# Regrouping the modulation products of a three-times-run feed-forward block

## The chip, the cores and the metric

The kernel runs on one core of one Trainium2 chip. The metric is the device time of one execution in microseconds (us).

## The reference

The program is a two-layer trunk over 512 latent tokens and 256 context tokens of width 1024. Each layer has a feed-forward half-step, a mixer (four head groups), and a second feed-forward half-step, all in float32. Every half-step is scaled and shifted by modulation vectors that come from a conditioning vector:

```
m  = split(silu(c) @ w_mod[l] + b_mod[l], 9)
h  = h + 0.5 * m[2] * swiglu(modulate(rms_norm(h), m[0], m[1]), w_gu[l], w_down[l])
...
swiglu(h): gate, up = split(h @ w_gu); return (silu(gate) * up) @ w_down
```

What matters here is that `w_mod` (1024 x 9216 for each layer) is multiplied with two vectors (latent and context conditioning), and that these products are worked out beside the feed-forward of another step, some blocks of 128 columns at a time.

## The kernel before, in words

Each engine has its own program, and semaphores tie them. `ffn_seven` is the feed-forward block for all 768 tokens; it runs three times (layer 0 first and second half-step, layer 1 first half-step), in the stretches that begin at about 47, 1250 and 1776 us. TensorE (PE) takes each float32 product as three products of high and low parts. ScalarE (ACT) makes the high parts of weights, VectorE (DVE) the low parts (`*_lo_made`), and DVE also adds up partial products, makes the gated product and adds the residual.

The hidden width is cut into 22 blocks `n`, and these into groups of sizes `SIZES` = (4, 2, 4, 4, 4, 4), which begin at `FIRST` = (0, 4, 6, 10, 14, 18). Blocks 0 to 3 (`PLAIN`) are done as plain gate and up products, the others as seven smaller products (`gate_up`, L1543). After each group `j` comes its way down: eight output tiles `t` = 0 to 7 (PE in `down`, L1570; DVE in `way_down`). On DVE, `add_down(j, t)` (L1335) waits for tile t of PE and adds it to `h`. PE's tile t from 4 on waits for `add_down(j, t - 4)`, whose bank it takes, and for the low part of its weights: tile 7 waits for the low part "7" (`down_lo_made(dve, j, "7")`, L928), which DVE makes in its turn at t = 3. PE's last k of a tile in a group waits for `ring_lo_made` (L1329), the low part of the last block's gated product.

The modulation products are `mod_product(n)` on DVE, n = 0 to 23 in each `ffn_seven`: two passes over a loaded tile of 128 x 1024 (L1276). They all share ONE buffer, `w_mod[0]`. SyncE (SP) fills it by `load_mod(n)` (L280), and that load waits for `mod_used`, the end of product n - 1. After each fourth product (n = 3, 7, 11, ...) two small additions of the bias follow (`mod_biased`, L301), with waits. The table `mods_of` says at which block or way down a product stands; the code of each engine reads it. On DVE the product stands in the program's own order, so whatever stands behind it waits while it waits for its load.

SP issues in the order of its program too: weights (`load`, L966) and modulation tiles from one queue, each after the wait that says that its buffer is free. DVE's part for blocks 0 to 3 ends in `scaled(n, 1)` (L1402), which empties the bank of the up product; PE's tile 1 of way down 0 waits for `scaled(3, 1)`.

Before, product 6 stands at block 3, 7 in way down 0, 8 at block 4, 9 at block 6, 10 to 13 in way down 2 at t = 0, 2, 4, 6; 14 at block 10, 15 to 18 in way down 3; 19 at block 14, 20 to 23 in way down 4, in the same places.

Of the kernel before, what the change touches and what calls it, by code (L numbers as in the profile page):

```python
# [23 lines left out]
KD = D_MODEL // P  # L24
# [48 lines left out]
def build_trunk(nc, A):  # L73
    with ExitStack() as ctx:
# [60 lines left out]
        w_mod = [tmp("w_mod_one", [P, D_MODEL]), w_mod_two]  # L135
# [654 lines left out]
        def ffn_seven(l, which, following, mod_plan, fresh, nxt):  # L790
# [6 lines left out]
            LAST = len(SIZES) - 1  # L797
# [5 lines left out]
            def last_of(n):  # L803
                return n + 1 == N or GROUP_OF[n + 1] != GROUP_OF[n]
# [32 lines left out]
            RAWS = len(raw_at[0])  # L837

            mods_of = {n: (2 * n, 2 * n + 1) for n in range(PLAIN)}
            mods_of[PLAIN - 1] = (6,)  # L840
            mods_of["down", 0] = (7,)
            count = 8
            for j in (1, 2, 3, 4):
                mods_of[FIRST[j]] = (count,)
                mods_of["down", j] = tuple(range(count + 1, count + (5 if j > 1 else 1)))
                count += 1 + len(mods_of["down", j])
            MODS = 24
            assert count == MODS

            def order_of(n):  # L850
                return FIRST_ORDER if n == PLAIN else range(7)
# [109 lines left out]
            with nc.Block() as block:  # L961
                @block.sync
                def _(sp):

                    def load(s, src):
                        sp.dma_start(raw[s][:, 0:KD * P], src).then_inc(raw_loaded[s].sem, 16)  # L966

                    def load_mod(n):
                        mod_load(sp, ml, 0, mj0 + n, n)

                    def gate_raw_free(n):
                        if n == 0:
                            sp.wait_ge(lo_ready[0].sem, lo_ready[0].at(1))
                            return
                        lo_there(sp, "gate", n)
                        for p in (3, 4, 5) if n >= PLAIN else ():
                            sp.wait_ge(*sum_at(p, n))

                    def up_raw_free(n):
                        if n < PLAIN:  # L980
                            lo_there(sp, "up", n)
                            return
                        for p in (2, 3, 4):
                            sp.wait_ge(*sum_at(p, n))
                        lo_there(sp, 6, n)

                    for j, z in enumerate(SIZES):
                        for n in range(FIRST[j], FIRST[j] + z):
                            mods = mods_of.get(n, ())
                            gate_raw_free(n)  # L990
                            load(0, DOWN[j, 0] if last_of(n) else A["wgu"][l, which, 2 * n + 2])
                            for m in mods[:1]:
                                load_mod(m)
                            up_raw_free(n)
                            load(1, DOWN[j, 1] if last_of(n) else A["wgu"][l, which, 2 * n + 3])
                            for m in mods[1:]:
                                load_mod(m)
                        if z == 4:
                            lo_there(sp, j, "01")
                            load(0, DOWN[j, 2])  # L1000
                            lo_there(sp, j, "2")
                            lo_there(sp, j, "3")
                            load(1, DOWN[j, 3])
                        n = FIRST[j] + z
                        srcs = following if j == LAST else [A["wgu"][l, which, 2 * n + s] for s in range(2)]
                        freed_by = (("4", "5"), ("6", "7")) if z == 4 else (("01", "45"), ("23", "67"))
                        mods = mods_of.get(("down", j), ())
                        for m in mods[:1]:
                            load_mod(m)
                        for s, src in enumerate(srcs):  # L1010
                            for unit in freed_by[s]:
                                lo_there(sp, j, unit)
                            load(s, src)
                            for m in mods[1:2] if s == 0 else mods[2:]:
                                load_mod(m)

                @block.gpsimd
# [193 lines left out]
                def _(dve):  # L1211
# [59 lines left out]
                    def mod_product(n):  # L1271

                        dve.wait_ge(mod_loaded[0].sem, mod_loaded[0].at(16 * (n + 1)))
                        dve.wait_ge(mod_used[0].sem, mod_used[0].at(n))
                        for w in range(2):
                            mm = dve.scalar_tensor_tensor(out=w_mod[0][:, :] if w else mod_waste[n >= 2 * PLAIN - 1][:, :], in0=w_mod[0][:, :],  # L1276
                                                          scalar=1.0, in1=cond_rows[:, w, :], op0=ALU.mult, op1=ALU.mult,
                                                          accum_out=mod_all[:, ml, w, mj0 + n:mj0 + n + 1])
                        mm.then_inc(mod_used[0].sem, 1)
                        if n % 4 == 3:  # L1280
                            mod_biased(dve, ml, mj0 + n - 3, mj0 + n + 1, (n + 1,))
                            dve.wait_ge(mod_ready.sem, mod_ready.at(n // 4 + 1))
# [62 lines left out]
                    def way_down(j):  # L1345
                        z, n = SIZES[j], FIRST[j] + SIZES[j]
                        mods = mods_of.get(("down", j), ())
                        for unit in ("3", "4", "5") if z == 4 else ():
                            down_lo_made(dve, j, unit)
                        if j == LAST:  # L1350
                            norm_gains(dve, *nxt[0:3], 1)
                            shifts_lo(dve, nxt[0], nxt[2], nxt[3], 1, nxt[4])
                        if j == 0:
                            quarter_lo(0)
                        for m in mods if j == 0 else ():
                            mod_product(m)
                        for t in range(KD):
                            if j == LAST and t == 7:
                                gained_lo(dve, 6, nxt[3], hn_hi_ready.at(KD + 1 + 8), nxt[4])
                            if j < LAST and t == 7:  # L1360
                                (slot_lo_made if z == 4 else weight_sum)(dve, 5 if z == 4 else 4, n)
                            add_down(j, t)
                            if j == 0 and t == 1:
                                quarter_lo(1)
                            if z == 4 and t == 1:
                                down_lo_made(dve, j, "6")
                            if j < LAST and t == (2 if z == 4 else 0):
                                gate_lo_made(n)
                            for m in mods[t // 2:t // 2 + 1] if j and t % 2 == 0 else ():
                                mod_product(m)  # L1370
                            if j == 0 and t == 2:
                                second_sum()
                                quarter_lo(4)
                            if z == 4 and t == 3:
                                down_lo_made(dve, j, "7")
                            if j == 0 and t == 3:
                                fourth_sum()
                                quarter_lo(5)
                            for kind, p in (NEXT_4 if z == 4 else NEXT_2).get(t, ()) if j < LAST else ():
                                kind(dve, p, n)  # L1380
                            if j == LAST and t == 5:
                                whole_lo(2)
                            if j == LAST and 0 < t < 7:
                                gained_lo(dve, t - 1, nxt[3], hn_hi_ready.at(KD + 1 + t + 1), nxt[4])
                        if j == 0:
                            quarter_lo(3)
                            quarter_lo(6)
# [12 lines left out]
                    def scaled(n, s):  # L1400
                        dve.wait_ge(*product_at(n, ("gate", "up")[s]))
                        dve.tensor_tensor((gate, glu)[s][:, 0:NTX], plain_ps(n, s), rstd[:, 0:NTX], ALU.mult).then_inc(combined.sem, 1)  # L1402

                    for n in range(PLAIN):
# [10 lines left out]
                        elif n == 2:  # L1415
# [2 lines left out]
                        dve.scalar_tensor_tensor(out=tanh_g[:, 0:nt], in0=tanh_g[:, 0:nt], scalar=1.0, in1=gate[:, 0:nt],  # L1418
                                                 op0=ALU.add, op1=ALU.mult).then_inc(silu_ready.sem, 1)
                        mod_product(mods[0])  # L1420
                        scaled(n, 1)
                        if not last_of(n):
                            up_lo_made(n + 1)
# [2059 lines left out]
```

## Time and profile before

| what | value |
|---|---|
| times of three runs | 3268.81, 3269.22 and 3277.28 us, median 3269.22 |
| the profiled execution | 3277.28 us, of which 3275.5 us is the span |
| mean granted TensorE clock | 0.981 |
| busy share of the span | PE 96%, PE weight load 85%, DVE 71%, ACT 41%, POOL 12% |
| DMA | 264.44 MB, mean 81 GB/s |

Times in the trace are counted from the start of the span. PE's matmuls overlap, so that one that is listed with 340 ns starts some 177 ns after the last; PE's pace is read from the starts. The clock is given as a share of full speed: 1.00 is 2.4 GHz and 0.50 is 1.2 GHz.

### The profile page before, as it was taken

How to read it: one execution, taken by the hardware profiler on the slowest of the kernel's cores; microseconds unless marked ns; L12 is line 12 of the kernel's file. 1: busy time of each engine (PE TensorE's matmuls, PEld its weight loads, DVE VectorE, ACT ScalarE, POOL GpSimd, SP SyncE). 2: the span in 40 equal slices, each digit the busy share in tenths (PEclk: the TensorE clock that was granted, in tenths of full speed). 3: DMA queues.
4: the chain of work that ended last, by engine and by line, in shares of the span. 5: the costliest groups of instructions: out<-in, count | busy, mean ns of one | idle time of the engine just before them, and what ended most of it. 6: DMA issues, size and time to landing. Idle time of an engine off the chain costs nothing. (4 is left out here: it accounts for less than half of the span.)

```text
span 3275.5 us, 66998 instructions
## 1 busy us (share of the span) xinstructions
PE 3131.6 (96%) x27418; PEld 2777.3 (85%) x27418; DVE 2318.3 (71%) x3964; ACT 1336.3 (41%) x2382; POOL 405.9 (12%) x291
## 2 busy tenths in 40 slices
PE   6999999999988999999999999999999989899998
PEld 5899999886667878899998899999895668699897
DVE  4988788665666658888887988888665766554353
ACT  3343345225664333444334343334335654344231
POOL 2000001001706310000001000000003445110000
PEclk8999999999999999999999999999999999899999
DMA  5323332441000012222322323222341000133232
GB/s 206 107 71 97 97 101 68 150 153 73 1 18 3 11 51 90 90 88 87 103 90 69 102 87 98 97 91 78 131 148 45 2 19 4 48 88 98 86 94 88
DMA packets 70946, 264.44 MB, mean 81 GB/s; under 512 B 7840, under 2 KB 8992, under 8 KB 70048
## 3 DMA queue, kind: packets, MB, share of 16 engines
q1 hardware_dynamic: 70256, 256.95, 24.2%
q8 instruction: 183, 3.00, 0.4%
q10 hardware_dynamic: 432, 3.88, 0.3%
q14 instruction: 75, 0.61, 0.1%
HBM read 258.70 MB, written 2.10 MB: 80 GB/s over the span
## 5 line engine op out<-in xcount | busy, mean ns | idle before, releaser
L241 PE MATMUL ps<-hn_hi,w_hi 128*128 128x258 f32 (+1 forms) x1408 | 319.5, 308 | 10.7 <-PEq L961 6.6
L241 PE MATMUL ps<-hn_hi,w_lo 128*128 128x258 f32 (+1 forms) x1408 | 317.9, 307 | 0.0
L241 PE MATMUL ps<-hn_lo,w_hi 128*128 128x258 f32 (+1 forms) x1408 | 316.9, 306 | 0.0
L218 ACT ACTIVATE w_hi<-raw 128x1024 fp32r<-128x1024 f32 (+1 forms) x119 | 131.3, 1104 | 445.2 <-PE ps L241 313.8
L1055 ACT ACTIVATE pair_hi<-slot_sum 128x512 fp32r<-128x512 f32 x216 | 135.7, 630 | 387.2 <-DVE slot_sum L903 387.2
L1543 PE MATMUL ps<-m_hi,pair_hi 128*128 128x386 f32 x864 | 293.4, 340 | 0.0
L1543 PE MATMUL ps<-m_lo,pair_hi 128*128 128x386 f32 x864 | 293.4, 340 | 0.0
L223 DVE TENSOR_TENSOR w_lo<-raw,w_hi 128x1024 fp32r<-128x1024 f32 (+1 forms) x119 | 154.0, 1294 | 156.3 <-ACT w_hi L218 156.3
L241 PEld LDWEIGHTS ps<-hn_hi,w_hi 128*128 128x128 f32 x1408 | 221.2, 192 | 24.6 <-issue 10.2
L1022 POOL TENSOR_TENSOR out_sb<-out_sb,h_sq 128x768 f32<-128x768 f32 x18 | 36.6, 2034 | 1566.7 <-ACT h_sq L1207 1566.7
L241 PEld LDWEIGHTS ps<-hn_lo,w_hi 128*128 128x128 f32 x1408 | 219.9, 191 | 12.3
L241 PEld LDWEIGHTS ps<-hn_hi,w_lo 128*128 128x128 f32 x1408 | 219.5, 191 | 12.1
L1543 PE MATMUL ps<-m_hi,slot_lo 128*128 128x386 f32 x648 | 219.3, 338 | 0.0
L1570 PE MATMUL ps<-ring,pair_hi 128*128 128x512 f32 x960 | 209.8, 341 | 6.2 <-DVE ring L1329 6.2
L1335 DVE SCALAR_TENSOR_TENSOR h<-ps,mod,h 128x512 f32<-128x512 f32 (+1 forms) x288 | 162.9, 611 | 33.3 <-PE ps L1570 32.7
L1570 PEld LDWEIGHTS ps<-ring,pair_hi 128*128 128x128 f32 x960 | 148.7, 190 | 28.3 <-DVE ring L1329 7.1
L1543 PEld LDWEIGHTS ps<-m_hi,pair_hi 128*128 128x128 f32 x864 | 162.7, 188 | 1.3 <-DVE pair_lo L911 0.7
L1543 PEld LDWEIGHTS ps<-m_lo,pair_hi 128*128 128x128 f32 x864 | 163.2, 189 | 0.0
L1543 PE MATMUL ps<-m_lo,w_hi 128*128 128x386 f32 x432 | 147.0, 340 | 0.0
L1543 PE MATMUL ps<-m_hi,w_hi 128*128 128x386 f32 x432 | 146.7, 340 | 0.0
L1543 PE MATMUL ps<-m_hi,w_lo 128*128 128x386 f32 x432 | 146.2, 338 | 0.0
L1543 PE MATMUL ps<-m_hi,pair_lo 128*128 128x386 f32 x432 | 145.1, 336 | 0.0
(390 smaller groups left out, 7926.8 us busy)
## 6 DMA issues: line engine op xcount, KB each, us to landing
raw<-wgu SPq DMA_DIRECT2D x176, 512.0 KB, 3.7
w_mod_one<-wmod SPq DMA_DIRECT2D x100, 512.0 KB, 3.8
raw<-wdn SPq DMA_DIRECT2D x66, 512.0 KB, 3.7
raw<-win SPq DMA_DIRECT2D x44, 512.0 KB, 4.6
w_mod_two<-wmod SPq DMA_DIRECT2D x28, 512.0 KB, 3.7
raw<-wdn_last SPq DMA_DIRECT2D x16, 704.0 KB, 4.0
w_mod_first<-wmod_first SPq DMA_DIRECT2D x4, 2048.0 KB, 23.2
raw<-wout SPq DMA_DIRECT2D x16, 512.0 KB, 3.7
```

Source lines behind the costliest of these rows:

```text
L218: act.activation(w_hi[s][:, 0:kt, :].rearrange("p k n -> p (k n)"), raw[s][:, 0:kt * P], ACT.Copy).then_inc(hi_ready[s].sem, 1)
L223: dve.tensor_tensor(w_lo[s][:, 0:kt, :].rearrange("p k n -> p (k n)"), raw[s][:, 0:kt * P], w_hi[s][:, 0:kt, :].rearrange("p k n -> p (k n ...
L241: mm = pe.matmul(out[:, o:o + b - a], w[:, k, :], m[:, k, a:b], start=(k == 0 and w is w_hi[s] and m is mov_hi), stop=(k == kt - 1 and w i ...
L1022: pool.tensor_tensor(sum_sq[:, 0:NT], sum_sq[:, 0:NT], h_sq[:, :], ALU.add).then_inc(sq_summed.sem, 1)
L1055: act.activation(flat(slot_hi[p]), quarter(3) if p == 6 else slot_sum[p][:, :], ACT.Copy).then_inc(slot_hi_ready.sem, 1)
L1335: mm = dve.scalar_tensor_tensor(out=h[:, t, span], in0=down_ps(j, t)[:, span], scalar=mod_all[:, l, w, (part + 2) * KD + t:(part + 2) * KD ...
L1543: mm = pe.matmul(bank(n, p), w[:, k, :], m[:, k, 0:HW], start=(k == 0 and w is slot_hi[p] and m is M_OF[p][0]), stop=(k == LP - 1 and w is ...
L1570: mm = pe.matmul(down_ps(j, t)[:, a:b], w[:, o + k, :], m[:, k, a:b], start=(k == 0 and w is slot_hi[p] and m is ring_hi), stop=(k == z - ...
```

## The change

The table `mods_of` is written anew, and the places that read it follow. Products 6 and 7 both stand at block 3, one straight after the other and ahead of `scaled(3, 1)`. None is left in way down 0, nor at blocks 4, 6, 10 and 14. Product 8 moves to block 7. Way downs 2, 3 and 4 take five each (9 to 13, 14 to 18, 19 to 23): the first ahead of `add_down(j, 0)`, the four others after `add_down(j, t)` for t = 0, 1, 2, 3. On SP the four later loads of a way down all stand behind the load of the next group's gate weights and ahead of that of its up weights. In way down 5 (`LAST`), `gained_lo` of tile 6 moves from ahead of `add_down(5, 7)` to behind it.

```diff
             mods_of = {n: (2 * n, 2 * n + 1) for n in range(PLAIN)}
-            mods_of[PLAIN - 1] = (6,)
-            mods_of["down", 0] = (7,)
-            count = 8
-            for j in (1, 2, 3, 4):
-                mods_of[FIRST[j]] = (count,)
-                mods_of["down", j] = tuple(range(count + 1, count + (5 if j > 1 else 1)))
-                count += 1 + len(mods_of["down", j])
+            mods_of[FIRST[2] + 1] = (8,)
+            mods_of.update({("down", j): tuple(range(5 * j - 1, 5 * j + 4)) for j in (2, 3, 4)})
             MODS = 24
...
                             load(s, src)
-                            for m in mods[1:2] if s == 0 else mods[2:]:
+                            for m in mods[1:] if s == 0 else ():
                                 load_mod(m)
...
-                        for m in mods if j == 0 else ():
+                        for m in mods[:1]:
                             mod_product(m)
                         for t in range(KD):
-                            if j == LAST and t == 7:
-                                gained_lo(dve, 6, nxt[3], hn_hi_ready.at(KD + 1 + 8), nxt[4])
...
-                            for m in mods[t // 2:t // 2 + 1] if j and t % 2 == 0 else ():
+                            for m in mods[1 + t:2 + t]:
                                 mod_product(m)
...
-                            if j == LAST and 0 < t < 7:
+                            if j == LAST and t:
                                 gained_lo(dve, t - 1, nxt[3], hn_hi_ready.at(KD + 1 + t + 1), nxt[4])
...
                         mod_product(mods[0])
+                        if last_of(n):
+                            mod_product(mods[1])
                         scaled(n, 1)
```

`gained_lo` (L458) makes the low part of the next block's input from a finished tile of `h`; a block ends, and the next begins, once all engines are through.

The scratch tile that takes the unwanted output of a product (`mod_waste`) changes its index with product 7, from `n >= 2 * PLAIN - 1` to `n >= 2 * PLAIN`.

## Rows read from the trace of the kernel before

**Rows 1.** The page, part 1: busy time of each engine.
```profile
PE 3131.6 (96%) x27418; PEld 2777.3 (85%) x27418; DVE 2318.3 (71%) x3964; ACT 1336.3 (41%) x2382; POOL 405.9 (12%) x291
```

**Rows 2.** PE's waits in the first `ffn_seven`: total, times, longest.
```profile
PE ps L1570 <- DVE ring L1329: 2.1, 1, 2.1
```

**Rows 3.** Timeline of PE, way down 2: starts of tiles 0, 6, 7.
```profile
262.59 0.75 PE L1570 MATMUL ps<-ring,w_hi 128*128 128x512 f32 x3
...
287.81 0.87 PE L1570 MATMUL ps<-ring,pair_hi 128*128 128x512 f32 x4
...
292.03 0.74 PE L1570 MATMUL ps<-ring,slot_hi 128*128 128x512 f32 x3
```

**Rows 4.** Timeline of DVE, way down 2: start, us, what, idle before.
```profile
272.28 1.22 DVE L1276 SCALAR_TENSOR_TENSOR mod_waste<-w_mod_one,cond_rows 128x1024 f32<-128x1024 f32 x1 [0.98 <-DMA w_mod_one<-wmod]
...
274.58 1.14 DVE L1335 SCALAR_TENSOR_TENSOR h<-ps,mod,h 128x512 f32<-128x512 f32 x2
...
280.71 0.08 DVE L1276 DVE_READ_ACCUMULATOR w_mod_one<-w_mod_one,cond_rows 128x1 f32 x1
...
281.10 1.14 DVE L1335 SCALAR_TENSOR_TENSOR h<-ps,mod,h 128x512 f32<-128x512 f32 x2
282.16 0.68 DVE L928 TENSOR_TENSOR slot_lo<-raw,slot_hi 128x512 fp32r<-128x512 f32 x1
```

**Rows 5.** Timeline of SP's issues, way down 2: start, us, what.
```profile
267.74 0.44 SPq L280 DMA_DIRECT2D w_mod_one<-wmod  x1
...
274.69 0.33 SPq L280 DMA_DIRECT2D w_mod_one<-wmod  x1
282.92 0.33 SPq L966 DMA_DIRECT2D raw<-wgu  x1
```

**Rows 6.** DMA issues of single loads (274.7, 383.4, 461.3 us): size, us to landing.
```profile
w_mod_one<-wmod SPq DMA_DIRECT2D x1, 512.0 KB, 3.4
...
w_mod_one<-wmod SPq DMA_DIRECT2D x1, 512.0 KB, 3.6
...
w_mod_one<-wmod SPq DMA_DIRECT2D x1, 512.0 KB, 4.5
```

**Rows 7.** Timeline of DVE at block 3: `scaled(3, 1)`, straight behind product 6.
```profile
119.12 0.95 DVE L1402 TENSOR_TENSOR out_sb<-ps,rstd 128x770 f32<-128x770 f32 x1
```

**Rows 8.** Timeline of PE in way down 0: start of tile 1.
```profile
121.97 0.85 PE L1570 MATMUL ps<-ring_first,w_hi 128*128 128x512 f32 x4
```

**Rows 9.** Timeline of DVE in group 1: product 8, and the last `ring_lo_made`.
```profile
169.28 1.22 DVE L1276 SCALAR_TENSOR_TENSOR mod_waste<-w_mod_one,cond_rows 128x1024 f32<-128x1024 f32 x1
...
187.57 1.22 DVE L1329 TENSOR_TENSOR ring<-up_s,ring 128x384 fp32r<-128x384 f32 x2
```

**Rows 10.** Timeline of PE in way down 1: matmuls after its wait.
```profile
188.85 1.41 PE L1570 MATMUL ps<-ring,pair_hi 128*128 128x512 f32 x4 [2.06 <-DVE ring L1329]
```

**Rows 11.** Table of stretches (us, then busy of PE, PEld, DVE, ACT, POOL; PEclk, DMA, GB/s).
```profile
189.10:192.60 3.50, 3.50 (x13) 2.96 (x12) 1.66 (x3) 1.15 (x2) 0.00 (x0) 0.51 0.02 9
2836.70:2841.30 4.60, 4.59 (x11) 3.63 (x12) 4.52 (x7) 3.11 (x6) 0.00 (x0) 0.50 0.59 158
974.80:981.00 6.20, 6.20 (x13) 3.05 (x14) 2.21 (x2) 3.22 (x4) 0.97 (x1) 0.50 0.17 68
204.00:262.00 58.00, 58.00 (x329) 58.00 (x329) 49.56 (x89) 29.46 (x56) 0.00 (x0) 1.00 0.30 92
```

**Rows 12.** Timeline of PE outside `ffn_seven`: two matmuls after long idle times.
```profile
2836.71 0.76 PE L241 MATMUL ps<-g_hi,w_hi 128*128 128x512 f32 x1 [6.06 <-DVE g_lo L1752]
...
974.75 1.23 PE L2846 MATMUL ps<-u,lora 32*128 32x512 f32 x2 [4.72 <-DMA lora<-lora]
```

**Rows 13.** Timeline of DVE at the end of way down 5.
```profile
574.31 2.42 DVE L458 SCALAR_TENSOR_TENSOR hn_lo<-h,moda,hn_hi 128x512 fp32r<-128x512 f32 x4
576.64 1.14 DVE L1335 SCALAR_TENSOR_TENSOR h<-ps,mod,h 128x512 f32<-128x512 f32 x2
```

**Rows 14.** Timeline of PE, way down 5: start of tile 7.
```profile
571.45 0.86 PE L1570 MATMUL ps<-ring,slot_hi 128*128 128x512 f32 x4
```

More of the change, by code:

```diff
@@ L839, in ffn_seven @@
             mods_of = {n: (2 * n, 2 * n + 1) for n in range(PLAIN)}
-            mods_of[PLAIN - 1] = (6,)
-            mods_of["down", 0] = (7,)
-            count = 8
-            for j in (1, 2, 3, 4):
-                mods_of[FIRST[j]] = (count,)
-                mods_of["down", j] = tuple(range(count + 1, count + (5 if j > 1 else 1)))
-                count += 1 + len(mods_of["down", j])
+            mods_of[FIRST[2] + 1] = (8,)
+            mods_of.update({("down", j): tuple(range(5 * j - 1, 5 * j + 4)) for j in (2, 3, 4)})
             MODS = 24
-            assert count == MODS
             def order_of(n):
@@ L1275, in mod_product @@
                         for w in range(2):
-                            mm = dve.scalar_tensor_tensor(out=w_mod[0][:, :] if w else mod_waste[n >= 2 * PLAIN - 1][:, :], in0=w_mod[0][:, :],
+                            mm = dve.scalar_tensor_tensor(out=w_mod[0][:, :] if w else mod_waste[n >= 2 * PLAIN][:, :], in0=w_mod[0][:, :],
                                                           scalar=1.0, in1=cond_rows[:, w, :], op0=ALU.mult, op1=ALU.mult,
```

## The prediction, made before the changed kernel was run

> **What bounds the kernel now.** I read the page first. PE is busy for 96% of the span and DVE for 71% [rows 1], so the question for any edit on DVE is whether PE ever waits for it. Next I read PE's waits within each of the three `ffn_seven` stretches. Once a stretch has got going, each lists a single wait, the same in all three: 2.1 us on the low part of the gated product [rows 2]. Everywhere else in there PE runs without a gap: in 204 to 262 us it is busy for the whole stretch at clock 1.00 [rows 11], and the tiles of way down 2 follow at a steady pace. Tile 0 starts at 262.59 and tile 7 at 292.03 [rows 3], so a tile takes (292.03 - 262.59) / 7 = 4.21 us. The reader is to keep that number: PE wants something new from DVE every 4.2 us of a way down. As PE is the bound, DVE's time counts only where it makes PE wait, and such a wait is then lost in full.
>
> The third view is the timeline of DVE beside that of SP's issues in way down 2. It gives the price of one modulation product. DVE starts it at 272.28 and is free at 274.58 [rows 4], which is 2.30 us. SP issues the next load at 274.69 [rows 5], 0.11 us after the buffer is given up. That load, with nothing else in flight, landed after 3.4 us; others issued alone 3.6 and 4.5 us [rows 6]. I read 37 such loads that were issued alone one by one; they lie between 3.3 and 4.5 us, the middle one at 3.6, which I take. DVE starts within 0.03 us of the landing. With one buffer, products that stand one right behind the other therefore come at a period of 2.30 + 0.11 + 3.6 + 0.03 = 6.04 us.
>
> **The change part by part.**
>
> *Way downs 2, 3 and 4 (nine in all).* Before, four products stand at every second tile: 2 x 4.21 = 8.4 us of PE's time for each, more than 6.04, so DVE's waits for the loads (0.98 us for the first [rows 4]) stay hidden. After, five stand ahead of tile 0 and behind tiles 0 to 3, one for each 4.21 us, and no load can run ahead of its predecessor's product. The first one's load is issued at the same place as that of product 10 before (267.74 [rows 5], just behind a weight load), so it starts at 272.28 as there. The fifth then starts at 272.28 + 4 x 6.04 = 296.44 and ends at 298.74. The other work of DVE between them (at most one `add_down`, one low part of 1.2 us and the bias) fits in the 3.7 us that DVE waits each time, so it adds nothing. But the low part "7" stands behind the fifth product: 0.68 us and the semaphore, so about 299.5. Before it was ready at 282.9 (282.16 + 0.68 [rows 4]). PE wants it at 292.03 [rows 3]. The wait is 299.5 - 292.03 = 7.5 us. The other demands of PE come out smaller and lie within it: tile 6 wants `add_down` of tile 2, behind the third product: 272.28 + 12.08 + 2.30 + 0.39 + 1.14 = 288.2 against 287.81 [rows 3]. In way down 4 the bias of products 20 to 23 also stands ahead of "7"; it costs 281.10 - 280.71 = 0.4 us [rows 4]. The sum is 9 x 7.5 + 3 x 0.4 = 68.7 us. The bounds come from the landing: with 3.4 us it is 0.8 less for each way down, with 4.5 us 3.6 more.
>
> What is queued behind: SP's load of the next group's up weights waits for "7" as well, before at 282.92 [rows 5], now at about 299.6; it lands at 303.2, DVE then has three sums and low parts (some 2.7 us) until PE's third product of the next block can run, at 305.9. PE gets there at 299.5 + 4.2 + 2 x 2.1 = 307.9 at full clock, later at a lower one. So the cover is 2 us; I cost it at nothing, and at up to 2 us for each way down if a load is slow.
>
> *Block 3.* Before, `scaled(3, 1)` starts at 119.12, right behind product 6 [rows 7]. After, product 7 stands between them, and its load can only be issued then: 119.12 + 0.11 + 3.6 + 0.03 = 122.86, the product to 125.16, the bias 0.4, `scaled` 0.95: ready at 126.5. PE wants it for tile 1 at 121.97 [rows 8]: 4.5 us, three times, 13.5 us. Bounds 4.3 to 5.4 each. That product 7 and its wait leave way down 0 gives nothing, since PE waits for nothing there.
>
> *Group 1.* Product 8 leaves block 4. DVE runs nearly without a gap from there (169.28) to the last `ring_lo_made` (187.57 to 188.79 [rows 9]), and PE waits for just that until 188.85 [rows 10]. Taking out 2.30 us, and with DVE ahead of PE already by the wait at block 3, ends the wait: 3 x 2.1 = 6.3 us gained.
>
> *Product 8 at block 7, products 9, 14 and 19 gone from blocks 6, 10 and 14.* Nothing: DVE comes to block 7 with 2.30 us less behind it than before, spends them there, and PE did not wait for it in that group. If that cover were gone, at most 2.30 us for each run of the block.
>
> *The end of way down 5.* Before, DVE works on `gained_lo` of tiles 5 and 6 from 574.31 on (2.42 us, so 1.2 each) and comes to the last `add_down` at 576.64 [rows 13], though PE is through with tile 7 at about 571.45 + 4.21 = 575.7 [rows 14], 575.9 with the last matmul's tail. After, that `add_down` starts at 575.9 and ends at 577.0, and `gained_lo` of tile 6 ends at 578.1, where before all was done at 577.7. The block ends 0.4 us later: 1.2 us for three. Bounds 0 and 1.2 each.
>
> *The clock.* PE loses more than the wait. After the 2.06 us of idle time the granted clock is 0.51 for 3.5 us [rows 10, 11], so 1.7 us are lost; it was so in two of the three runs of the block (in the third the clock stayed up). After 6.06 us of idle time PE works at 0.50 for 4.6 us, a loss of 2.3, and after 4.72 us for 6.2 us, a loss of 3.1 [rows 11, 12]. The new waits of 7.5 and 4.5 us are nearest to the 6.06 us one: 12 x 2.3 = 27.6 us, bounds 1.7 and 3.1 each. The removed wait gives back 2 x 1.7 = 3.4.
>
> Sum: 68.7 + 13.5 - 6.3 + 1.2 + 27.6 - 3.4 = 101.3 us. Against the profiled execution's own 3277.28 us (span 3275.5 and 1.8 around it) that is 3378.6. That execution was 8.1 us above the median of the three; on the median of 3269.22 it is 3370.5.
>
> One rule speaks against the change. Rows 4 to 6 show a consumer and a load that take turns on one buffer. The Trainium skill (Trainium Kernel Development and Optimization, Best Practices) asks for two buffers so that transfers overlap the work; two would bring the period down to the longer of 2.30 and the load's own, and this change leans on a single one harder than before. The landing itself is given by the Trainium skill (DMA: Bandwidth & Descriptors, Anatomy of one DMA) as about 2.0 us and bytes / 436e3, a fit for transfers issued from GpSimd; for 512 KB that is an estimate of 3.2 us against the 3.6 that the trace has for SP's. By it the period would be 5.6 and the sum some 16 us smaller. The rows decide.
>
> **The rivals.**
>
> *Slow landings.* Each load takes 4.5 us, as those behind a weight load and a few alone do [rows 6]: 9 x 3.6 + 3 x 0.9 = 35 us more, 3405. Against it: after the change four of five loads are issued with nothing beside them.
>
> *No penalty of the clock*, as in one of the three waits before: 27.6 less, 3343. For it one case in three; against it that all longer waits that I read came with a low clock.
>
> *The next group is late too.* The cover of 2 us behind "7" is not there: up to 9 x 2 = 18 us more, 3388.
>
> *The other side: the new waits don't reach PE.* Only the gain in group 1 is left: 3269.2 - 6.3 - 3.4 + 1.2 = 3260.7. For way down it needs a fifth product that ends 7.5 us sooner, so a period of 6.04 - 7.5 / 4 = 4.17 us and a landing of 1.7 us; the shortest seen is 3.3. For it speaks only that DVE as a whole has 29% idle.
>
> *No change to be measured.* The waits come, but their sum matches the 10 us gained: it needs the way downs at nothing and block 3 at 3 us each.
>
> **How the numbers follow.** The forecast with its own spread (landings 3.4 to 3.9, clock 1.7 to 3.1) has 0.70, slow landings 0.08, no clock penalty 0.08, the late next group 0.07, faster 0.04, no change 0.03. By bounds of the terms, the low end is 101.3 - 7.2 - 0.8 - 7.2 = 86 us (3355), the high end with all loads slow and the clock at its worst 101.3 + 35 + 9.6 + 2.4 = 148 (3417). The range 3338 to 3398 takes in the case without a clock penalty and most of the late next group, and leaves the slow landings and the two small cases outside. A measurement of this kernel tells 0.3% (10 us) from no change: slower by more 0.93, within 0.03, faster by more 0.04.
>
> **What would show it.** Right: in PE's waits of the changed kernel L1570 waits on the low part of L928 nine times, each around 7 us, three times on L1402 around 4.5 us, and no longer on L1329; DVE lists L1276 as waiting for `w_mod_one` about 5 times in way downs 2 to 4, 3.6 us each; starts of its products there are 6.0 us apart; the clock has a dip at each. Wrong: products closer than 5 us, or tile 7 less than 4 us late, or PE waiting after tile 7 on weights of the next block. What would make it wrong most easily is a landing that differs from 3.6 us, which counts four times in each of nine places.

## The result, and the profile after

The changed kernel takes 3370.54 us (median of 4 runs, 3368.69 to 3371.96) against 3271.68 us (4 runs, 3268.81 to 3277.28) for the kernel before: a ratio of 1.030, 95% interval 1.0282 to 1.0318. It is 98.9 us slower. The predicted time was 3370.5. The profiled execution after took 3370.19 us, with a span of 3368.4 us against 3275.5, so 92.9 us more.

The page's first part answers to [rows 1]. The number of instructions has not changed on any of these engines:

```profile
span 3368.4 us, 67001 instructions
PE 3153.7 (94%) x27418; PEld 2794.3 (83%) x27418; DVE 2325.9 (69%) x3964; ACT 1337.3 (40%) x2382; POOL 405.3 (12%) x291
```

DVE works 7.6 us longer and PE 22.1 us longer, so of the 92.9 us some 71 are idle time of PE. PE's waits within the first `ffn_seven` (total us, times, longest us) say where. Before there was one line, the 2.1 us on `ring` [rows 2]. After ("issue" is what the profile writes where it finds nothing that the engine waited for):

```profile
PE ps L1564 <- DVE slot_lo L922: 21.3, 3, 7.4
...
PE ps L1564 <- issue: 4.3, 1, 4.3
PE ps L1564 <- DVE h L1329: 0.6, 2, 0.5
PE ps L1564 <- DVE ring L1323: 0.2, 1, 0.2
```

The line numbers are six to eight lower than before, as the edit is shorter: L1564 is PE's way down (before L1570), L922 `down_lo_made` (L928), L1329 `add_down` (L1335), L1323 `ring_lo_made` (L1329), L1270 `mod_product` (L1276), L960 `load` (L966). The other two runs of the block list 21.5 and 20.8 us on the low part (three waits each), 4.3 and 4.2 on the "issue" line, and 0.5 and 0.2 on `ring`.

DVE's timeline in way down 2 (start, us, what, idle before) answers to [rows 4] and shows how it comes about:

```profile
274.10 1.22 DVE L1270 SCALAR_TENSOR_TENSOR mod_waste<-w_mod_one,cond_rows 128x1024 f32<-128x1024 f32 x1 [3.81 <-DMA w_mod_one<-wmod]
...
280.13 1.23 DVE L1270 SCALAR_TENSOR_TENSOR mod_waste<-w_mod_one,cond_rows 128x1024 f32<-128x1024 f32 x1 [2.59 <-DMA w_mod_one<-wmod]
...
286.27 1.23 DVE L1270 SCALAR_TENSOR_TENSOR mod_waste<-w_mod_one,cond_rows 128x1024 f32<-128x1024 f32 x1 [2.10 <-DMA w_mod_one<-wmod]
...
292.33 1.23 DVE L1270 SCALAR_TENSOR_TENSOR mod_waste<-w_mod_one,cond_rows 128x1024 f32<-128x1024 f32 x1 [1.11 <-DMA w_mod_one<-wmod]
...
298.44 1.23 DVE L1270 SCALAR_TENSOR_TENSOR mod_waste<-w_mod_one,cond_rows 128x1024 f32<-128x1024 f32 x1 [2.67 <-DMA w_mod_one<-wmod]
300.74 0.69 DVE L922 TENSOR_TENSOR slot_lo<-raw,slot_hi 128x512 fp32r<-128x512 f32 x1
...
304.98 0.69 DVE L897 TENSOR_TENSOR slot_sum<-raw 128x512 f32<-128x512 f32 x1 [1.45 <-DMA raw<-wgu]
```

Five products, each waiting for its load. Their starts are (298.44 - 274.10) / 4 = 6.09 us apart, and only then, at 300.74, is the low part "7" made that PE has wanted since tile 6 was through. SP's issues of these loads (answering to [rows 5]; start, us from the first issue to the last of a line, what), with the up weights behind "7" as the last line:

```profile
269.55 0.43 SPq L280 DMA_DIRECT2D w_mod_one<-wmod  x1
...
276.51 18.56 SPq L280 DMA_DIRECT2D w_mod_one<-wmod  x4
301.50 0.33 SPq L960 DMA_DIRECT2D raw<-wgu  x1
```

PE's timeline of the same place, with tile 1 of way down 0 and the wait on `ring` in way down 1 ahead of it (answering to [rows 3, 8, 10]; 264.40 is tile 0 of way down 2, 290.24 tile 6, 301.48 tile 7):

```profile
125.28 1.62 PE L1564 MATMUL ps<-ring_first,w_hi 128*128 128x512 f32 x4 [4.30 <-issue]
...
192.21 0.97 PE L1564 MATMUL ps<-ring,pair_hi 128*128 128x512 f32 x4 [0.19 <-DVE ring L1323]
...
264.40 0.87 PE L1564 MATMUL ps<-ring,w_hi 128*128 128x512 f32 x4
...
290.24 0.94 PE L1564 MATMUL ps<-ring,pair_hi 128*128 128x512 f32 x4 [0.45 <-DVE h L1329]
...
294.18 0.51 PE L1564 MATMUL ps<-ring,slot_lo 128*128 128x512 f32 x2
301.48 1.65 PE L1564 MATMUL ps<-ring,slot_hi 128*128 128x512 f32 x4 [6.79 <-DVE slot_lo L922]
```

The table of stretches adds the clock (us, then busy of PE, PEld, DVE, ACT, POOL; PEclk, DMA, GB/s). The first three lines are the three `ffn_seven`, from PE's first matmul to its last; the others are stretches just behind a wait:

```profile
46.00:605.00 559.00, 532.62 (x2956) 496.93 (x2956) 455.04 (x783) 220.31 (x389) 9.90 (x5) 0.97 0.27 85
1275.30:1833.30 558.00, 531.13 (x2956) 495.94 (x2956) 447.64 (x770) 216.82 (x381) 10.29 (x5) 0.98 0.27 85
1837.40:2396.60 559.20, 533.20 (x2956) 497.45 (x2956) 447.23 (x770) 216.32 (x380) 10.30 (x5) 0.97 0.27 85
...
125.30:130.20 4.90, 4.90 (x15) 4.22 (x16) 4.59 (x8) 3.73 (x6) 0.00 (x0) 0.50 0.13 8
301.50:304.30 2.80, 2.80 (x9) 2.41 (x10) 2.03 (x4) 0.00 (x0) 0.00 (x0) 0.50 0.52 186
403.40:406.70 3.30, 3.30 (x11) 2.82 (x12) 1.97 (x4) 0.00 (x0) 0.00 (x0) 0.50 0.51 159
2090.20:2096.30 6.10, 6.10 (x19) 5.23 (x20) 4.46 (x8) 1.70 (x3) 0.00 (x0) 0.50 0.28 86
```

The same three stretches of the kernel before:

```profile
47.40:575.80 528.40, 526.35 (x2956) 492.46 (x2956) 454.08 (x784) 219.77 (x389) 9.89 (x5) 0.99 0.28 90
1246.90:1773.00 526.10, 524.00 (x2956) 490.52 (x2956) 446.51 (x770) 216.51 (x381) 10.32 (x5) 1.00 0.29 91
1776.40:2302.50 526.10, 524.00 (x2956) 490.53 (x2956) 446.07 (x770) 216.12 (x380) 10.31 (x5) 1.00 0.29 91
```

From here on "the blocks" are these three lengths added up. After they make 559.0 + 558.0 + 559.2 = 1676.2 us, before 528.4 + 526.1 + 526.1 = 1580.6: 95.6 us more, all but 3 of the 98.9 by which the medians differ. This sum is the finer measure in the experiments, since it leaves out the rest of the kernel, which differed by some us from run to run (here the rest of the span was 2.7 us shorter after, though the waits at the ends of the blocks, which lie in it, had grown by 2.2).

### The profile page after: what moved, and what is told of

Same layout as the page of the kernel before. It is cut to its first block and busy times, and to the rows that moved or that the text cites. A ratio compares the mean times of both kernels' runs of the same rounds, so it can differ in the third digit from the quotient of the medians.

```text
span 3368.4 us, 67001 instructions
## 1 busy us (share of the span) xinstructions
PE 3153.7 (94%) x27418; PEld 2794.3 (83%) x27418; DVE 2325.9 (69%) x3964; ACT 1337.3 (40%) x2382; POOL 405.3 (12%) x291
## 5 line engine op out<-in xcount | busy, mean ns | idle before, releaser
L1537 PE MATMUL ps<-m_lo,pair_hi 128*128 128x386 f32 x864 | 293.7, 340 | 0.0
L1537 PE MATMUL ps<-m_hi,pair_hi 128*128 128x386 f32 x864 | 293.0, 339 | 0.0
L241 PEld LDWEIGHTS ps<-hn_lo,w_hi 128*128 128x128 f32 x1408 | 221.4, 192 | 12.3
L1537 PE MATMUL ps<-m_hi,slot_lo 128*128 128x386 f32 x648 | 219.6, 339 | 0.0
L1564 PE MATMUL ps<-ring,pair_hi 128*128 128x512 f32 x960 | 207.9, 339 | 2.9 <-DVE h L1329 2.0
L1329 DVE SCALAR_TENSOR_TENSOR h<-ps,mod,h 128x512 f32<-128x512 f32 (+1 forms) x288 | 162.4, 611 | 15.0 <-PE ps L1564 14.4
L1564 PEld LDWEIGHTS ps<-ring,pair_hi 128*128 128x128 f32 x960 | 147.2, 188 | 25.7 <-issue 3.7
L1537 PEld LDWEIGHTS ps<-m_lo,pair_hi 128*128 128x128 f32 x864 | 163.4, 189 | 0.0
L1537 PEld LDWEIGHTS ps<-m_hi,pair_hi 128*128 128x128 f32 x864 | 162.9, 189 | 0.0
L1564 PE MATMUL ps<-ring,slot_hi 128*128 128x512 f32 (+1 forms) x384 | 97.9, 383 | 63.5 <-DVE slot_lo L922 63.5
L1537 PE MATMUL ps<-m_lo,w_hi 128*128 128x386 f32 x432 | 147.2, 341 | 0.0
L1537 PE MATMUL ps<-m_hi,w_hi 128*128 128x386 f32 x432 | 146.8, 340 | 0.0
L1537 PE MATMUL ps<-m_hi,w_lo 128*128 128x386 f32 x432 | 146.4, 339 | 0.0
```

Of the source, the lines that this page charges most:

```text
L241: mm = pe.matmul(out[:, o:o + b - a], w[:, k, :], m[:, k, a:b], start=(k == 0 and w is w_hi[s] and m is mov_hi), stop=(k == kt - 1 and w i ...
L1329: mm = dve.scalar_tensor_tensor(out=h[:, t, span], in0=down_ps(j, t)[:, span], scalar=mod_all[:, l, w, (part + 2) * KD + t:(part + 2) * KD ...
L1537: mm = pe.matmul(bank(n, p), w[:, k, :], m[:, k, 0:HW], start=(k == 0 and w is slot_hi[p] and m is M_OF[p][0]), stop=(k == LP - 1 and w is ...
L1564: mm = pe.matmul(down_ps(j, t)[:, a:b], w[:, o + k, :], m[:, k, a:b], start=(k == 0 and w is slot_hi[p] and m is ring_hi), stop=(k == z - ...
```

## The experiments

Each kernel was profiled and timed beside the kernel before on the same chip, several times except where it says one run. Diffs against the changed kernel say "from after", the others "from before".

**Product 7 back in way down 0** (from after).

```diff
+            mods_of[PLAIN - 1] = (6,)
+            mods_of["down", 0] = (7,)
...
-                        if last_of(n):
-                            mod_product(mods[1])
```

> The changed kernel with product 7 back in way down 0. Theory (product 7 stands ahead of scaled(3, 1) and waits there for a load that can't be issued sooner, so PE waits 4.3 us three times and then runs at the low clock): PE's three waits at the start of way down 0 vanish with their clock dips, 12.8 + 5.9 = 18.7 us less, 3352 us; nine waits of 7 us on L922-like low parts stay. Rival (the wait only moves into way down 0 or group 1, since the same load and product have to be fitted in): 3365 to 3371 us, and a wait on ring of about 2 us is back in group 1.

It took 3350.93 us, ratio 1.0256 (1.0239 to 1.0273). The three "issue" waits are gone and the blocks are 1654.8 us, 21.4 less than after. The waits of PE in its first `ffn_seven`:

```profile
PE ps L1564 <- DVE slot_lo L924: 20.2, 3, 7.5
...
PE ps L1564 <- DVE ring L1325: 0.2, 1, 0.2
```

So the line that the profile calls "issue" is the wait behind product 7, 12.8 us in the three blocks. With it the loss to the low clock in the blocks falls by 5.2 us, from 29.2 to 24.0. (This loss is half of PE's busy time at clock 0.50, added up over the trace's records of the granted clock.) The other 3 us or so are the nine waits, which came out 2 us shorter here, and trifles. The wait on `ring` stays small, too: it is the moving of product 8 out of block 4 that ended it, not that DVE had got ahead at block 3.

**The five products spread over the way down** (from after): ahead of tile 0 and behind tiles 2, 4, 6 and 7.

```diff
-                            for m in mods[1:] if s == 0 else ():
+                            for m in mods[1:2] if s == 0 else mods[2:]:
...
-                            for m in mods[1 + t:2 + t]:
+                            for m in {2: mods[1:2], 4: mods[2:3], 6: mods[3:4], 7: mods[4:5]}.get(t, ()):
```

> The changed kernel, with the five products of way downs 2 to 4 kept but placed ahead of tile 0 and behind tiles 2, 4, 6 and 7, and the last three loads behind that of the up weights, as before the change. Theory (one buffer makes a product and its load take turns at 6.0 us, tiles come at 4.2 us, and low part 7 is queued behind the fifth product): all nine waits of about 7 us and their dips vanish, 63.6 + 2 + 19 = 85 us less, 3286 us. Rival (five products are more than DVE can bear in a way down, wherever they stand): the waits move to the next block, and the time stays above 3340 us.

It took 3280.7 us, ratio 1.0042 (1.0026 to 1.0059). The blocks are 1589.1, 87.1 less than after where 85 were expected. All nine waits on the low part are gone; in the first `ffn_seven` PE waits within the block only here:

```profile
PE ps L1564 <- issue: 4.6, 1, 4.6
...
PE ps L1564 <- DVE ring L1323: 0.2, 1, 0.2
```

Five products in a way down are thus no burden. That each comes one tile behind the last, ahead of "7", is what costs.

**The low part "7" ahead of the fifth product** (from after). The place of one instruction on DVE is changed, nothing else.

```diff
+                            if z == 4 and t == 3:
+                                down_lo_made(dve, j, "7")
                             for m in mods[1 + t:2 + t]:
                                 mod_product(m)
...
-                            if z == 4 and t == 3:
-                                down_lo_made(dve, j, "7")
```

> The changed kernel with low part 7 made ahead of the fifth product of a way down, behind add_down of tile 3; all products and loads as in the changed kernel. Theory (what hurts is that low part 7 is queued behind the fifth product and its load): it comes 6.04 - 1.05 = 5.0 us sooner, the nine waits shrink from 7.1 to about 2.1 us, 45 us less and a few less for the clock, about 3320 us. Rival (PE waits for a bank or for the next group's weights as much as for low part 7): less than 15 us gained, 3355 us or more.

It took 3316.59 us, ratio 1.0154 (1.0137 to 1.0171), where some 3320 was expected; the blocks are 51.0 us shorter than after. The waits on the low part shrink to about 2 us, but a new one appears behind them, one I had not foreseen: the next block's first product wants the bank of tile 4, and `add_down(j, 4)`, which empties it, stands behind the fifth product.

```profile
PE ps L1564 <- DVE slot_lo L922: 5.5, 3, 2.0
...
PE ps L1537 <- DVE h L1329: 2.2, 2, 1.2
```

This new wait (L1537) comes in five of the nine way downs and is 5.9 us in all. DVE is still late by a product's wait and work; what was late at "7" is now in part late at the end.

**Four products close together** (from before). All of before stays, but the four of a way down come behind tiles 0, 1, 2, 3 instead of 0, 2, 4, 6.

```diff
-                            for m in mods[1:2] if s == 0 else mods[2:]:
+                            for m in mods[1:] if s == 0 else ():
...
-                            for m in mods[t // 2:t // 2 + 1] if j and t % 2 == 0 else ():
+                            for m in mods[t:t + 1] if j else ():
```

> The kernel before, its four products in way downs 2 to 4 put behind tiles 0, 1, 2 and 3 and the later loads ahead of that of the up weights, nothing else changed. Theory (period 6.04 us against 4.2 us): the fourth product ends where the fourth of the changed kernel does, low part 7 is one period earlier than there, so PE waits 7.06 - 6.04 = 1.0 us in each of nine, with or without a dip of the clock: 3281 to 3296 us. Rival (it is the fifth product that is too much, four are borne wherever they stand): 3272 us, no wait.

It took 3286.11 us (3281.76 to 3298.76), ratio 1.0055 (1.0038 to 1.0072). One product fewer makes the waits shorter by nearly a period (7.1 to 1.6 us each), as the theory has it, but I had sized them too small: 14.7 us in nine waits of 1.0 to 2.9 us against 1.0 each. (The execution that was profiled is the longest of the four, so its waits may be longer than those of the others; the median lies within the 3281 to 3296 that I had expected.) The longest came where one load landed after 5.3 us: once a chain is late at all, a slow landing in it reaches PE. PE's waits in the first `ffn_seven`:

```profile
PE ps L1570 <- DVE slot_lo L928: 5.9, 3, 2.9
```

Two of the three, in PE's timeline:

```profile
291.68 0.97 PE L1570 MATMUL ps<-ring,slot_hi 128*128 128x512 f32 x4 [1.07 <-DVE slot_lo L928]
...
387.94 0.97 PE L1570 MATMUL ps<-ring,slot_hi 128*128 128x512 f32 x4 [2.92 <-DVE slot_lo L928]
```

The clock after such short waits, from the table of stretches: behind the 1.07 us and behind one of 1.95 us it stays at 1.00, behind the 2.92 us it falls (0.66 is the mean over both levels). Behind two others of the nine, of 1.90 and 2.13 us, it falls too.

```profile
291.60:295.00 3.40, 3.32 (x19) 2.94 (x20) 2.13 (x5) 0.00 (x0) 0.00 (x0) 1.00 0.50 154
387.90:392.00 4.10, 4.06 (x16) 3.44 (x17) 2.34 (x5) 0.00 (x0) 0.00 (x0) 0.66 0.43 128
484.80:488.50 3.70, 3.67 (x21) 3.21 (x22) 2.12 (x5) 0.00 (x0) 0.00 (x0) 1.00 0.42 142
```

**Products of half the length** (from after): from product 9 on over 512 of the 1024 columns, with the load as before. The kernel leaves out the other half of each of these sums.

```diff
+                            c = slice(0, 512 if n > 8 else D_MODEL)
-                            ... in0=w_mod[0][:, :], ... in1=cond_rows[:, w, :]
+                            ... in0=w_mod[0][:, c], ... in1=cond_rows[:, w, c]
```

> The changed kernel, where each product from 9 on is taken over the first 512 of 1024 columns only (half of the sum is left out); loads unchanged. Theory (a period is product, issue and landing in turn): a product takes about 1.25 in place of 2.30 us, the fifth ends 5 x 1.05 = 5.2 us sooner, the nine waits shrink from 7.1 to 1.8 us: 47 us less and up to 8 for the clock, ratio to the kernel before 1.014. Rival (the landing alone sets the pace, and the products lie within it): less than 12 us gained, ratio 1.026 or more.

It took 3303.04 us, ratio 1.0097 (1.0078 to 1.0116), a little better than the 1.014 expected. A product takes 1.23 us in place of 2.30, so the fifth ends about 5 x 1.07 us sooner, and the waits fall from 63.6 to 17.2 us, 1.9 each (1.8 expected):

```profile
PE ps L1565 <- DVE slot_lo L922: 5.7, 3, 2.3
```

The surprise is the clock: as the waits are short, it falls at fewer of them (four of the nine), and its loss in the blocks goes from 29.2 to 16.9 us (up to 8 us less was expected).

**Half the load as well** (the same, and of each of these tiles only 256 KB are loaded).

```diff
+                        sp.dma_start(w_mod[0][:, 0:512], A["wmod"][ml, mj0 + n, :, 0:512]).then_inc(mod_loaded[0].sem, 16)
```

> As the kernel with short products (from 9 on, over 512 columns), and in addition the load of each of these is cut to these 512 columns, 256 KB (half of the tile and of the sum is left out). Theory: the landing falls too. From 4.0 us for 704 KB and 3.6 for 512 KB I estimate 3.1 for 256 KB, 0.5 us less for each of four loads: the waits of 1.8 us go, 16 us less than with short products alone and up to 8 for the clock, ratio to the kernel before 1.007. Rival (the landing is all fixed cost, the same for half the bytes): no more than with short products alone, ratio 1.014.

It took 3281.52 us, ratio 1.0040 (1.0025 to 1.0054), where 1.007 was expected. No wait is left in way downs 2 to 4. The list of DMA issues has a half load of way down 2 so (size, us to landing; a full one is in [rows 6]):

```profile
w_mod_one<-wmod SPq DMA_DIRECT2D x1, 256.0 KB, 2.5
```

Of the 30 half loads with no other load in flight, 28 landed within 2.4 to 2.9 us, the middle one at 2.6; one took 3.2 and one 5.0. Those of 512 KB take 3.6. I had taken 3.1 for the half one: too much. The landing is thus a real part of the period: the 1 us less for each load ended what was left of the waits. The fit that the prediction cited, the Trainium skill (DMA: Bandwidth & Descriptors, Anatomy of one DMA), gives an estimate of 2.6 us for 256 KB, by a fit for transfers issued from GpSimd. That agrees with these loads, which SP issues, while its estimate of 3.2 for 512 KB is below the 3.6 of the trace.

**`gained_lo` of tile 6 back ahead of the last `add_down`** (from after, one run).

```diff
+                            if j == LAST and t == 7:
+                                gained_lo(dve, 6, nxt[3], hn_hi_ready.at(KD + 1 + 8), nxt[4])
...
-                            if j == LAST and t:
+                            if j == LAST and 0 < t < 7:
```

> The changed kernel with gained_lo of tile 6 back ahead of the last add_down of way down 5. A look at the trace, since the time is too coarse for it. Theory (with gained_lo behind it, DVE's last work of the block ends later, and the next block starts later): PE's wait between this block and the next one goes back from 3.7 to 4.4 us to 2.9 to 3.5 us, as in the kernel before. Rival (the block's end is set by other engines, and the 0.7 us comes from the waits elsewhere in it): it stays at 3.7 to 4.4 us.

It took 3359.71 us beside 3269.36 for the kernel before; one run says little of a few us. PE's waits between an `ffn_seven` and what follows do say something: they are 3.1, 2.7 and 3.3 us here, 3.7, 4.1 and 4.4 after, and 3.1, 3.4 and 3.5 before. The moved instruction accounts for the whole of that growth.

**Product 8 later, and 9 behind it, nothing else** (from before): product 8 to block 6, product 9 to block 8.

```diff
-                mods_of[FIRST[j]] = (count,)
+                mods_of[{1: FIRST[2], 2: FIRST[2] + 2}.get(j, FIRST[j])] = (count,)
```

> The kernel before, with product 8 moved from block 4 to block 6 and product 9 from block 6 to block 8, nothing else changed. Theory (product 8 is what makes the last gated product of group 1 late; blocks 6 and 8 have room): the three waits of 2.1 us on L1329 and the clock's dips after them go, 6.3 + 3.4 = 9.7 us less, ratio 0.997. Rival (DVE is late in group 1 from the backlog of way down 0, product or not, and what is taken there comes back at block 6 or 8): no change, ratio 1.000, or a wait elsewhere.

It took 3258.53 us (8 runs, 3251.57 to 3263.95) against 3266.55 (13 runs), ratio 0.9973 (0.9962 to 0.9984): 8.0 us faster, a little under the 0.3% that I had named as what can be told, yet with this many runs the interval leaves out 1. The three waits on `ring` fall from 2.1 to 0.2 us and the blocks are 10.6 us shorter than before (9.7 expected). This is the good part of the change (which puts 8 at block 7), alone:

```profile
PE ps L1570 <- DVE ring L1329: 0.2, 1, 0.2
```

**The three repairs together** (from after): 7 back in way down 0, the five spread, `gained_lo` back. What is left of the change is product 8 at block 7 and the taking of 9, 14 and 19 into the way downs.

> The changed kernel with products 6 and 7 back where they were, gained_lo of tile 6 back ahead of the last add_down, and the five products of way downs 2 to 4 ahead of tile 0 and behind tiles 2, 4, 6 and 7. Theory: of the change only what frees group 1 is left, 9.7 us less than the kernel before, ratio 0.997. Rival (the product behind tile 7 delays the next block's low parts): waits at blocks 10, 14 or 18, ratio 1.000 or more.

It took 3256.2 us (6 runs, 3250.76 to 3261.57), ratio 0.9961 (0.9949 to 0.9974): faster than both kernels. PE has one wait of 0.2 us in the first block and the clock hardly falls:

```profile
43.20:567.30 524.10, 523.82 (x2956) 490.97 (x2956) 452.61 (x784) 219.70 (x390) 10.29 (x5) 1.00 0.28 91
```

The blocks are 1570.4 us, against 1570.0 in the run above. The intervals of the two overlap, so which of them is better stays open.

## Why the prediction was right, and where it missed

The mechanism, the sign and the total held; the terms, by the profiled runs:

| term | predicted us | measured us |
|---|---|---|
| waits in nine way downs | 68.7 | 65.6 |
| block 3 | 13.5 | 12.8 |
| wait on `ring` ended | -6.3 | -5.4 |
| end of way down 5 | 1.2 | 2.2 |
| low clock, net | 24.2 | 21.5 |
| sum | 101.3 | 96.7 |

The measured sum stands against 97.8 in the trace: 95.6 in the blocks and 2.2 at their ends. Median against median the kernel is 98.9 us slower. That the predicted time came out within 0.1 us is thus partly luck: the predicted sum of 101.3 was 2.4 us above the measured 98.9 (and 4.6 above its own terms as measured), and it was put on a median of three runs that was 2.5 us below the median of four.

*Way downs.* Nine waits, 63.6 us or 7.1 each (6.1 to 7.6), and 2.0 us on `add_down` beside them. The period is 6.09 us in way down 2, and 6.03 in the mean of the 36 of all nine (5.7 to 6.4), against 6.04, built from 2.30, 0.11, the landing and 0.03. In way down 2 the first product began 9.70 us behind PE's start of tile 0 (274.10 - 264.40), as before (272.28 - 262.59 = 9.69), and PE took up tile 7 at 301.48, 37.1 us behind tile 0, where 36.9 was worked out (299.5 - 262.59). That the wait is 6.8 us there and not 7.5 comes from PE being late already: at tile 6 it had waited for `add_down` of tile 2 (the 0.45 us at 290.24, which cost it 0.6 us from start to start), one of the small demands that the prediction had within its one term. The spread products (all nine waits gone) and the low part put first (7.1 to 2 us each) show that it is the order on DVE: PE's low part stood behind a product that waits for its load. Half products and half loads show that the period is product plus landing, since either one cuts the waits. A second buffer was not tried.

*What DVE's waits look like.* I had said 3.6 us ahead of each product. The trace has 3.81, 2.59, 2.10, 1.11 and 2.67: the `add_down` and the low parts between the products run inside that time. Their sum does not matter, as the start of a product is set by the landing; but whoever looks for 3.6 us of idle time would have found the theory wrong when it was not.

*Block 3.* The wait is there three times, 4.3 us against 4.5. I had said that the profile would put it down to L1402. It says "issue", and only the experiment with product 7 back in its place shows whose it is. DVE's timeline there:

```profile
121.53 1.23 DVE L1270 SCALAR_TENSOR_TENSOR mod_waste_first<-w_mod_one,cond_rows 128x1024 f32<-128x1024 f32 x1 [3.48 <-DMA w_mod_one<-wmod]
...
124.22 0.96 DVE L1394 TENSOR_TENSOR out_sb<-ps,rstd 128x770 f32<-128x770 f32 x1
```

L1394 is `scaled(3, 1)`; it ends at 125.18, and PE's tile 1 starts at 125.28 (above).

*The wait on `ring`.* Ended, with 0.2 to 0.5 us left of 2.1. The prediction gave two reasons for it, and the experiments keep one: with block 3 as before, and with product 8 alone moved, it ends as well.

*The end of way down 5.* 0.7 us each and not 0.4, and that near size came out of two misses. The order on DVE is as worked out: the last `add_down` starts right behind PE's last matmul. But the `gained_lo` of tile 6 behind it takes 2.17 us, where the prediction had 1.1 (577.0 to 578.1), and an addition of POOL runs beside it:

```profile
605.05 1.14 DVE L1329 SCALAR_TENSOR_TENSOR h<-ps,mod,h 128x512 f32<-128x512 f32 x2 [0.43 <-PE ps L1564]
606.11 2.17 DVE L458 SCALAR_TENSOR_TENSOR hn_lo<-h,moda,hn_hi 128x512 fp32r<-128x512 f32 x2
...
605.53 1.80 POOL L1016 TENSOR_TENSOR out_sb<-out_sb,h_sq 128x768 f32<-128x768 f32 x1 [3.96 <-ACT h_sq L1201]
```

And before, not all was done at 577.7, as the prediction has it: the same addition of POOL then ended last, at 578.39.

```profile
576.35 2.04 POOL L1022 TENSOR_TENSOR out_sb<-out_sb,h_sq 128x768 f32<-128x768 f32 x1 [3.97 <-ACT h_sq L1207]
```

From the end of PE's last matmul (575.83 before, 605.01 after) to the end of the last engine it is 2.56 us before and 608.28 - 605.01 = 3.27 after, 0.7 more, as in PE's waits.

*The next group's up weights.* The cover of 2 us behind "7" held: DVE waited 1.45 us for them at 304.98 (above), and PE lists no wait in the block that follows. That cost of nothing was right.

*The clock.* The half of PE's busy time at 0.50 counts as lost, as the same work then takes twice as long. In the blocks that is 29.2 us after and 7.7 before: 21.5 against 24.2. The kernel with the three repairs, which has no wait to speak of within the blocks, still shows 3.7, so the twelve waits take (29.2 - 3.7) / 12 = 2.1 us each, where I had 2.3.

*The rivals.* Slow landings: the periods of 5.7 to 6.4 exclude them as a rule. No clock penalty: refuted by the 29.2 us against 7.7 before. The next group late: refuted above. Waits that don't reach PE, and no change: refuted by the nine waits.

## What to carry to other kernels

On an engine that works in the order of its program, what matters of a hidden operation is not its length but what stands behind it: an operation that waits for a load, put ahead of something that the bounding engine wants soon, turns the load's time into the whole kernel's. With one buffer the period is work plus landing plus the two hand-overs, here 6.0 us; compare it with the pace at which the bounding engine wants its next thing (4.2 us a tile), multiply the difference by the number of loads in the chain (here four), and take off the slack of what stands behind it. Here there was next to none: with a product every 4.21 us "7" would have been ready at about 272.28 + 4 x 4.21 + 2.30 + 0.77 = 292.2, and PE wanted it at 292.03. Split an edit of several moves into its moves before judging it: here moving product 8, with 9 behind it, was worth 8 us, and the other moves lay on top of it with some 106 (blocks of 1676.2 against 1570.0).

## What the runs showed of the hardware

The time at the low clock has little to do with the length of the wait ahead of it. After 6.79 us of waiting it lasted 2.8 us, after 7.07 us 3.3, after 6.13 us 6.1, and after 4.30 us 4.9 (the table of stretches above). Short waits in the blocks of the kernels here: of the 16 of 1.0 to 1.7 us none was followed by a fall, of the 18 of 1.8 to 2.1 us 13, and of the three of 2.3 to 3.6 us all. A wait shortened from 7 to 2 us therefore gives back more than its 5 us: with the half products the loss fell by 12.3 us over nine waits.

The landing of a 512 KB load with nothing beside it was 3.6 us as a rule (3.3 to 3.9 for 43 of them after), of a 256 KB load 2.4 to 2.9 us. Single ones were as slow as 5.3 us (512 KB) and 5.0 us (256 KB).

The first of the two instructions of `gained_lo` takes 0.74 us on DVE with POOL idle. Beside POOL's addition of 128 x 768 it took 1.77 to 2.41 us, in all three runs of the block before and after, and ended 0.5 to 0.6 us behind POOL's, by the profile's times for POOL, which are rough. `add_down`, which reads its partial sums from the banks that PE fills, started beside that addition too (576.64 before) and took its usual 1.14 us. Why the two differ was not tested.
